# Per-head output of an mLSTM mixer: tokens on the partitions and transposed back, or channels on the partitions all the way

## The chip, the cores and the metric

The kernel runs on one core of one Trainium2 chip. The metric is the time of one execution on the device in microseconds (us); the number given is the median of the runs.

## What is computed

Two layers of a decoder over 512 prompt tokens and 8 sample tokens, all in float32. Each layer projects the input (`w_in`), runs three mixers side by side (causal pooling, mLSTM with four heads of width 128, a spatial-gating MLP), projects back (`w_out`), and then runs a dense or a mixture-of-experts SwiGLU. The change touches the prompt part of the mLSTM heads only. For one head, with the weights `wts[t,s]` of earlier tokens `s` in the sum of token `t`:

```python
num = einsum('btsh,bshv->bthv', wts, v)          # 512 tokens x 128 channels
den = sum(wts, axis=2)                           # one number a token
h   = num / maximum(abs(den), exp(-m_t))[..., None]
hm  = rms_norm(h, mlstm_norm_w)                  # mean of squares over the 128 channels
y_m = sigmoid(o) * hm
```

Both kernels use that the normalisation makes the division unnecessary: the result is `num * w / sqrt(mean(num^2) + EPS * max(|den|, exp(-m))^2)`.

## The kernel before

Activations lie with channels on the 128 partitions and tokens along the free axis. A weight matrix is streamed in slabs of 128 output channels. For each slab TensorE runs 48 matmuls: 8 blocks of the contraction, two halves of 260 tokens, three products of split operands (`slab`, `mm` at L750). ScalarE makes the high part of the weights of a coming slab and VectorE the low part (`split`), and VectorE takes the finished slab out of PSUM into `z` (L2027).

The input projection of a layer has 22 slabs, n = 0 to 21. Behind slab n each engine runs `mixers(L, n)`, a schedule written out by hand: a step of head h stands at n = 5+3h, 6+3h, 7+3h and 8+3h (`head_of`). So every engine does its part of the heads between two slabs, in program order, and the engines meet at semaphores.

- Step 5 (n = 5+3h): TensorE transposes V and K of the head to token rows (L916, L918) and spreads a row of gate values over the partitions (`pick`, a matmul over 4 partitions). ScalarE copies these out (`vtok`, `ktok`) and makes `E`.
- Step 6: TensorE computes K-Q scores into four pieces; VectorE multiplies them into `E`, which then holds the weights `wts` with source tokens on the partitions (piece i: 512, 384, 256 and 128 columns). A transpose of 8 columns for the sample tokens stands between them (L930).
- Step 7: TensorE forms `num` and `den`. Ten 128x128 blocks of `E` are the stationary operand and `vtok` with a column of ones (129 columns) the moving one, so tokens come out on the partitions (L941). Then four matmuls `kw` x `vtok` give the new state and, for h > 0, eight one-column matmuls read the sample state (`read_state`). VectorE and ScalarE make the per-token factor from `den` and the squares (L1933 to L1944, L1467 to L1471), and VectorE scales `num` by it (L1945).
- Step 8: TensorE transposes the head back, four times 128x128 (L903), and ScalarE copies it into `z`, scaled by the norm weight (L1445). VectorE updates the sample state of the head (L1955 to L1958), which `read_state` of the next step 7 needs, and for the last head (n = 17) that of n = 18 (L955).

Float32 matmuls stand in the trace as two records each, float32 transposes as one.

Of the kernel before, what the change touches and what calls it, by code (L numbers as in the profile page):

```python
# [26 lines left out]
ACT = mybir.ActivationFunctionType  # L27
ALU = mybir.AluOpType
# [65 lines left out]
C_ID, C_BLK, C_TRI, C_ONE, C_MEAN, C_MEANH, C_INVW, C_RC, C_VAL = 0, 128, 256, 384, 385, 386, 387, 389, 421  # L94
NCONST = C_VAL + 5


def build(nc, A, O):
    ctx = ExitStack()
    with ctx:  # L100
# [133 lines left out]
        tcol, a = view(ry, a, 2, TT * H)  # L234
        den, a = view(ry, a, TT)
        dneg, a = view(ry, a, TT)
        rms, a = view(ry, a, TT)
# [29 lines left out]

        acol = tcol[:, 0].rearrange("p (i h) -> p i h", h=H)
        em_col = tcol[:, 1].rearrange("p (a b h) -> p a b h", b=2, h=H)

        def pairs(ap):
            return ap.rearrange("p (a b) -> p a b", b=2)

        def by_rows(h):

            return z[:, Z_K + 3 * h, 0:SEQ].rearrange("p (a b d) -> p a b d", b=2, d=P)
# [67 lines left out]
        def two(ap):  # L344
# [8 lines left out]
        nd = aux[:, 2:4, 0:2 * (P + 1)].rearrange("p a (b c) -> p a b c", c=P + 1)  # L353
# [32 lines left out]
        nd_ready, nd_den, sq_then_rms, ms_ok, h_row, kw_ready, c_ready, c_ev, c_out = (  # L386
            sem(s) for s in ("nd_ready", "nd_den", "sq_then_rms", "ms_ok", "h_row", "kw_ready", "c_ready", "c_ev", "c_out"))
        hm, hr, hy2 = (sem(s) for s in ("hm", "hr", "hy2"))
# [141 lines left out]
        def _(pool):  # L530
# [29 lines left out]
            for L in range(DEPTH):  # L560
# [120 lines left out]
                for h in range(H - 1):  # L681
                    pool.wait_ge(sig_o, H * L + h + 1)
                    pool.wait_ge(hr, H * L + h + 1)
                    at = z[:, Z_O + h, 0:SEQ]
                    pool.tensor_tensor(at, z[:, Z_Q + 3 * h, 0:SEQ], at, ALU.mult).then_inc(hy2, 1)
# [62 lines left out]
        def _(pe):  # L748
# [137 lines left out]
            def mixers(L, n):  # L886

                if n == 4:
                    pe.wait_ge(gate_em, L + 1)
                    for i in range(TT):  # L890
                        nc.tensor.transpose(aux[:, 2, i * H:(i + 1) * H], rows[:, R_A, i * P:(i + 1) * P], ident[0:H, 0:H])
                    for i in range(TT):
                        nc.tensor.transpose(aux[:, 2, (TT + i) * H:(TT + i + 1) * H], rows[:, R_EM, i * P:(i + 1) * P], ident[0:H, 0:H])
                    mm(aux[:, 2, 2 * TT * H:2 * TT * H + 3 * H * NB], const[0:H, C_ONE:C_ONE + 1].to_broadcast([H, P]),
                       rows[:, R_F, 0:3 * H * NB]).then_inc(acol_t, 1)

                h = head_of(n, 8)
                if h is not None:
                    hn = H * L + h
                    pe.wait_ge(w_ready, TT * (hn + 1))  # L900
                    pe.wait_ge(h_row, hn + 1)
                    for t in range(TT):
                        last = nc.tensor.transpose(aux[:, 0, t * P:(t + 1) * P], z[:, Z_K + 3 * h, t * P:(t + 1) * P], ident)  # L903
                    last.then_inc(hm, 1)

                h = head_of(n, 5)
                if h is not None:
                    hn = H * L + h
                    z_in(pe, L, Z_V + 3 * h)
                    z_in(pe, L, Z_K + 3 * h)  # L910
                    if hn:
                        pe.wait_ge(c_ev, hn)
                        pe.wait_ge(h_row, hn)
                    pe.wait_ge(acol_ok, L + 1)
                    for i in range(TT):
                        nc.tensor.transpose(aux[:, 1, i * P:(i + 1) * P], z[:, Z_V + 3 * h, i * P:(i + 1) * P], ident)  # L916
                    for i in range(TT):
                        last = nc.tensor.transpose(aux[:, 2, i * P:(i + 1) * P], z[:, Z_K + 3 * h, i * P:(i + 1) * P], ident)  # L918
                    last.then_inc(kv_t, 1)
                    mm(aux[:, 3, :], pick(H, h), rows[:, R_G, 0:SEQ]).then_inc(gb_ready, 1)  # L920
# [13 lines left out]
                if h is not None:  # L934
                    hn = H * L + h
                    pe.wait_ge(e_ready, TT * (hn + 1))
                    for t in range(TT):
                        pe.wait_ge(w_ready, TT * hn + max(t, 1) + 1)
                        for i in range(t + 1):
                            at = E_AT[i] + (t - i) * P  # L940
                            last = mm(nd[:, t // 2, t % 2], E[:, at:at + P], vtok[:, i, :], i == 0, i == t)  # L941
                    last.then_inc(nd_ready, 1)
                    pe.wait_ge(kw_ready, TT * (hn + 1))
                    for i in range(TT):
                        last = mm(aux[:, 1, 0:P + 1], kw[:, i], vtok[:, i, :], i == 0, i == TT - 1)
                    last.then_inc(c_ready, 1)
                    if h:
                        read_state(L, h - 1, aux[:, 1, 132:140])
                    if h == H - 1:
                        pe.wait_ge(st_k, L + 1)  # L950
                        mm(aux[:, 1, 144:144 + H * NB], bcol(C_ONE), qn.rearrange("p h b -> p (h b)")).then_inc(st_den, 1)

                if n == 18:
                    pe.wait_ge(hr, H * (L + 1))
                    read_state(L, H - 1, aux[:, 0, 0:NB])  # L955
                    pe.wait_ge(g_sq, 2 * L + 2)
                    pe.wait_ge(c_ev, H * (L + 1))
                    for j in range(2):
                        mm(aux[:, 1 + j, :], blk, gr[:, j, 0:SEQ])
                        last = mm(aux[:, 3, NB * j:NB * (j + 1)], blk, gr[:, j, SEQ:TOK])  # L960
                    last.then_inc(g_mean, 1)
# [343 lines left out]
        def _(act):  # L1305
# [107 lines left out]
            def mixers(L, n):  # L1413
# [23 lines left out]
                if n == 4:  # L1437
                    act.wait_ge(acol_t, L + 1)
                    cp(tcol[:, :, :], aux[:, 2, 0:2 * TT * H].rearrange("p (r n) -> p r n", r=2))
                    cp(dcs[:, :, :, :], aux[:, 2, 2 * TT * H:2 * TT * H + 3 * H * NB].rearrange("p (h r b) -> p h r b", r=3, b=NB)).then_inc(acol_ok, 1)  # L1440

                h = head_of(n, 8)
                if h is not None:
                    act.wait_ge(hm, H * L + h + 1)
                    cp(z[:, Z_Q + 3 * h, 0:SEQ], aux[:, 0, :], scale=cols[:, 84 + 4 * L + h:85 + 4 * L + h]).then_inc(hr, 1)  # L1445
# [18 lines left out]
                if h is not None:  # L1464
                    hn = H * L + h
                    act.wait_ge(nd_den, hn + 1)
                    nc.scalar.activation(by_rows(h), nd[:, :, :, 0:P], ACT.Square).then_inc(sq_then_rms, 1)  # L1467
                    act.wait_ge(ms_ok, hn + 1)
                    nc.scalar.activation(rms[:, :], rms[:, :], ACT.Ln)
                    act.drain()  # L1470
                    nc.scalar.activation(rms[:, :], rms[:, :], ACT.Exp, scale=-0.5).then_inc(sq_then_rms, 1)  # L1471
# [5 lines left out]
                    if h:  # L1477
                        act.wait_ge(cq_done, H * L + h)
                        cp(numS[:, h - 1, :], aux[:, 1, 132:140])
                    if h == H - 1:  # L1480
                        cp(dS[:, :, :], aux[:, 1, 144:144 + H * NB].rearrange("p (h b) -> p h b", b=NB)).then_inc(st_d, 1)
                    cp(Cout[:, :], aux[:, 1, 0:P + 1]).then_inc(c_ev, 1)
# [343 lines left out]
        def _(dve):  # L1826
# [59 lines left out]
            def mixers(L, n):  # L1886
# [43 lines left out]
                if h is not None:  # L1930
                    hn = H * L + h
                    dve.wait_ge(nd_ready, hn + 1)
                    nc.vector.tensor_copy(pairs(den), nd[:, :, :, P]).then_inc(nd_den, 1)  # L1933
                    dve.drain()
                    stt(pairs(dneg), pairs(den), -1.0, em_col[:, :, :, h], ALU.mult, ALU.max)
                    dve.drain()
                    tt(den[:, :], den[:, :], dneg[:, :], ALU.max)
                    dve.drain()
                    stt(den[:, :], den[:, :], EPS, den[:, :], ALU.mult, ALU.mult)
                    dve.wait_ge(sq_then_rms, 2 * hn + 1)  # L1940
                    nc.vector.tensor_reduce(rms[:, :], z[:, Z_K + 3 * h, 0:SEQ].rearrange("p (t d) -> p t d", d=P), AXX, ALU.add)
                    dve.drain()
                    stt(rms[:, :], rms[:, :], 1.0 / DH, den[:, :], ALU.mult, ALU.add).then_inc(ms_ok, 1)
                    dve.wait_ge(sq_then_rms, 2 * hn + 2)  # L1944
                    tt(by_rows(h), nd[:, :, :, 0:P], rms[:, :].rearrange("p (a b c) -> p a b c", b=2, c=1).to_broadcast([P, 2, 2, P]),  # L1945
                       ALU.mult).then_inc(h_row, 1)

                h = head_of(n, 8)
                if h is not None:
                    hn = H * L + h  # L1950
                    dve.wait_ge(ct_in, 16 * (hn + 1))
# [53 lines left out]
            for L in range(DEPTH):  # L2005
# [27 lines left out]
                dve.wait_ge(hr, H * (L + 1))  # L2033
# [423 lines left out]
```

## Time and profile before

| | |
|---|---|
| median of 3 runs | 1693.99 us (1691.41 to 1694.36) |
| profiled execution, its own time | 1693.99 us |
| its span, first to last instruction | 1692.3 us |
| mean granted TensorE clock | 0.978 of full |
| TensorE busy (matmul) | 1629.4 us, 96% |
| VectorE, ScalarE, GpSimd busy | 697.8, 558.5, 249.9 us |

The profiled execution took as long as the median, and 1.7 us of it lie outside its span. Busy time of TensorE is modelled from starts and ends that overlap; what a group costs in a full queue is read from the start of its first instruction to the start of what follows.

### The profile page before, as it was taken

The numbers are of one execution on the slowest core, as the hardware profiler recorded it, in microseconds if no ns is written. First come the engines' busy times: TensorE is split into PE (matmuls) and PEld (weight loads), VectorE is DVE, ScalarE is ACT, GpSimd is POOL, SyncE is SP. The second block draws the span as 40 slices with busy tenths as digits, with TensorE's granted clock in tenths as the row PEclk, the third lists the DMA queues.
The fourth block names the chain that finished last, engine by engine and source line by source line (L and its number), as shares of the span: only waits on it lengthen the run. The fifth ranks groups of instructions, "written<-read, shape, count | busy, mean of one in ns | idle before, by whom it ended". The sixth has DMA issues, their size and how long they took to land. (4 is left out here: it accounts for less than half of the span.)

```text
span 1692.3 us, 29795 instructions
## 1 busy us (share of the span) xinstructions
PE 1629.4 (96%) x12582; PEld 1534.0 (91%) x12582; DVE 697.8 (41%) x1071; ACT 558.5 (33%) x950; POOL 249.9 (15%) x323
## 2 busy tenths in 40 slices
PE   7999999999999997989999989999999999999988
PEld 6999998999999996989999869898898989989978
DVE  3564635443244434555555351413314133142355
ACT  5232644222122324343226341413313133131252
POOL 5662301000000002116421030000000000002010
PEclk9999999999999999999999969999999999999999
DMA  5355452232233321413452426787787877879112
GB/s 175 89 85 136 133 179 62 88 94 101 80 89 98 110 77 51 123 58 90 116 108 96 162 100 205 247 272 279 224 298 243 278 277 227 294 237 357 69 52 89
DMA packets 73064, 260.03 MB, mean 154 GB/s; under 512 B 10152, under 2 KB 10672, under 8 KB 72928
## 3 DMA queue, kind: packets, MB, share of 16 engines
q1 hardware_dynamic: 59760, 219.51, 40.1%
q0 software_dynamic: 13184, 38.79, 8.1%
q8 instruction: 91, 1.49, 0.4%
q14 instruction: 29, 0.24, 0.1%
HBM read 237.19 MB, written 21.31 MB: 153 GB/s over the span
## 5 line engine op out<-in xcount | busy, mean ns | idle before, releaser
L750 PE MATMUL lin<-h_hi,whi 128*128 128x260 f32 x1616 | 430.5, 288 | 23.8 <-DVE h_lo L1831 23.6
L750 PE MATMUL lin<-h_lo,whi 128*128 128x260 f32 x1616 | 422.5, 283 | 0.0
L750 PEld LDWEIGHTS lin<-h_hi,whi 128*128 128x128 f32 x1616 | 306.7, 190 | 34.2 <-issue 28.3
L750 PE MATMUL lin<-h_hi,wlo 128*128 128x260 f32 x1616 | 326.4, 284 | 0.0
L750 PEld LDWEIGHTS lin<-h_lo,whi 128*128 128x128 f32 x1616 | 306.3, 190 | 0.3
L750 PE MATMUL lin<-zreg,wreg 128*128 128x160 f32 x2048 | 284.3, 301 | 1.7 <-issue 1.7
L750 PEld LDWEIGHTS lin<-zreg,wreg 128*128 128x128 f32 x2048 | 280.7, 191 | 4.8 <-issue 4.7
L750 PEld LDWEIGHTS lin<-h_hi,wlo 128*128 128x128 f32 x1616 | 249.9, 189 | 0.0
L1828 DVE TENSOR_TENSOR wlo<-wreg,whi 128x1024 fp32r<-128x1024 f32 (+1 forms) x140 | 182.3, 1304 | 86.6 <-ACT whi L1307 86.6
L1307 ACT ACTIVATE whi<-wreg 128x1024 fp32r<-128x1024 f32 (+1 forms) x140 | 151.6, 1089 | 72.2 <-DMA wreg<-in_ffn_w_down 26.7
L1828 DVE TENSOR_TENSOR region_b<-zreg,lin 128x160 f32<-128x160 f32 x88 | 28.3, 321 | 321.0 <-PE lin L750 321.0
L1668 ACT ACTIVATE zreg<-lin 128x160 f32<-128x160 f32 x88 | 26.6, 303 | 313.8 <-PE lin L750 313.8
L1828 DVE TENSOR_TENSOR zreg<-lin,zreg 128x520 f32<-128x520 f32 x79 | 55.1, 697 | 151.3 <-PE lin L750 145.8
L558 POOL TENSOR_TENSOR x<-x,zreg 128x520 f32<-128x520 f32 x16 | 27.0, 1685 | 575.8 <-DVE zreg L1831 575.8
L750 PE MATMUL lin<-zreg,ring_more 128*128 128x160 f32 x768 | 108.9, 302 | 0.0
L750 PEld LDWEIGHTS lin<-zreg,ring_more 128*128 128x128 f32 x768 | 106.9, 192 | 0.0
L750 PE MATMUL aux<-dw,whi 128*128 128x512 f32 x308 | 101.5, 400 | 0.0
L750 PE MATMUL lin<-gu_hi,whi 128*128 128x260 f32 x352 | 92.0, 283 | 0.0
L750 PE MATMUL lin<-gu_lo,whi 128*128 128x260 f32 x352 | 91.9, 282 | 0.0
L1828 DVE TENSOR_TENSOR dw<-wreg,dw 128x1024 fp32r<-128x1024 f32 x56 | 67.9, 1222 | 23.6 <-PE aux L750 21.6
L725 POOL DMA_DIRECT2D yslot<-zreg x7 | 3.9, 561 | 486.8 <-DVE ys L2162 486.8
L1828 DVE TENSOR_TENSOR zreg<-zreg,lin 128x520 f32<-128x520 f32 x30 | 20.9, 697 | 123.6 <-PE lin L750 122.2
(349 smaller groups left out, 2446.3 us busy)
## 6 DMA issues: line engine op xcount, KB each, us to landing
wreg<-in_moe_w_gate SPq DMA_DIRECT2D x64, 512.0 KB, 5.2
wreg<-in_moe_w_up SPq DMA_DIRECT2D x64, 512.0 KB, 5.9
wreg<-in_moe_w_down SPq DMA_DIRECT2D x56, 512.0 KB, 4.5
wreg<-in_w_in_slabs SPq DMA_DIRECT2D x44, 512.0 KB, 4.1
ring_more<-in_moe_w_gate SPq DMA_DIRECT2D x24, 512.0 KB, 4.6
ring_more<-in_moe_w_up SPq DMA_DIRECT2D x24, 512.0 KB, 4.5
wreg<-in_ffn_w_gate SPq DMA_DIRECT2D x22, 512.0 KB, 3.5
wreg<-in_ffn_w_up SPq DMA_DIRECT2D x22, 512.0 KB, 3.5
```

The lines of the kernel that those rows point to most:

```text
L558: pool.tensor_tensor(x[:, c], x[:, c], ut[:, 1], ALU.add).then_inc(x_pool, 1)
L725: pool.dma_start(yslot[e * CAP:e * CAP + P, :], ys0).then_inc(y_stored, 16)
L750: return nc.tensor.matmul(out, lhsT, rhs, start=start, stop=stop)
L1307: return nc.scalar.activation(out, in_, ACT.Copy, **k)
L1668: nc.scalar.activation(sg2[:, i % 2], lin[:, (e * 2 * FCH + 2 * i) % 4, 0:CAP], ACT.Silu).then_inc(act_out, 1)
L1828: return nc.vector.tensor_tensor(out, a, b, op)
```

## The change

`num` is formed with channels on the partitions: `vtok` is the stationary operand and a whole piece of `E` the moving one. A second matmul on each piece, with a stationary operand of 4 columns (ones in column h, else zeros, from the new constants at C_SEL), gives `den` as a row on partition h of four. The factor then needs the mean of squares over the partitions: two matmuls of 512 columns, one with the constant 1/128 on the squares and one that adds the row `EPS * max(...)^2` by `pick`. ScalarE takes the inverse root of all 128x512 of it, and VectorE multiplies. The transposes back, and the four transposes of the rows R_EM at n = 4 (L893), are gone.

```diff
 # TensorE, n == 4
-                    for i in range(TT):
-                        nc.tensor.transpose(aux[:, 2, (TT + i) * H:(TT + i + 1) * H], rows[:, R_EM, i * P:(i + 1) * P], ident[0:H, 0:H])
 # TensorE, step 8
+                    pe.wait_ge(nd_ev, hn + 1)
                     pe.wait_ge(w_ready, TT * (hn + 1))
-                    pe.wait_ge(h_row, hn + 1)
-                    for t in range(TT):
-                        last = nc.tensor.transpose(aux[:, 0, t * P:(t + 1) * P], z[:, Z_K + 3 * h, t * P:(t + 1) * P], ident)
-                    last.then_inc(hm, 1)
+                    mm(aux[:, 0, :], bcol(C_MEANH), z[:, Z_K + 3 * h, 0:SEQ], True, False)
+                    pe.wait_ge(ed_ok, hn + 1)
+                    mm(aux[:, 0, :], pick(H, h), rows[:, R_IG, 0:SEQ], False, True).then_inc(hm, 1)
 # TensorE, step 7
-                    for t in range(TT):
-                        pe.wait_ge(w_ready, TT * hn + max(t, 1) + 1)
-                        for i in range(t + 1):
-                            at = E_AT[i] + (t - i) * P
-                            last = mm(nd[:, t // 2, t % 2], E[:, at:at + P], vtok[:, i, :], i == 0, i == t)
+                    for i in range(TT):
+                        pe.wait_ge(w_ready, TT * hn + i + 1)
+                        w = E[:, E_AT[i]:E_AT[i] + SEQ - i * P]
+                        mm(aux[:, 3, i * P:SEQ], vtok[:, i, 0:P], w, i == 0, i == TT - 1)
+                        last = mm(aux[0:H, 1, i * P:SEQ], const[:, C_SEL + H * h:C_SEL + H * h + H], w, i == 0, i == TT - 1)
                     last.then_inc(nd_ready, 1)
 ...
 # ScalarE, step 8
-                    cp(z[:, Z_Q + 3 * h, 0:SEQ], aux[:, 0, :], scale=cols[:, 84 + 4 * L + h:85 + 4 * L + h]).then_inc(hr, 1)
+                    nc.scalar.activation(z[:, Z_K + 3 * h, 0:SEQ], aux[:, 0, :], ACT.Ln)
+                    act.drain()
+                    nc.scalar.activation(z[:, Z_K + 3 * h, 0:SEQ], z[:, Z_K + 3 * h, 0:SEQ], ACT.Exp, scale=-0.5).then_inc(hr, 1)
 # ScalarE, step 7
-                    act.wait_ge(nd_den, hn + 1)
-                    nc.scalar.activation(by_rows(h), nd[:, :, :, 0:P], ACT.Square).then_inc(sq_then_rms, 1)
-                    act.wait_ge(ms_ok, hn + 1)
-                    nc.scalar.activation(rms[:, :], rms[:, :], ACT.Ln)
-                    act.drain()
-                    nc.scalar.activation(rms[:, :], rms[:, :], ACT.Exp, scale=-0.5).then_inc(sq_then_rms, 1)
+                    act.wait_ge(nd_ready, hn + 1)
+                    cp(z[:, Z_Q + 3 * h, 0:SEQ], aux[:, 3, :])
+                    nc.scalar.activation(z[:, Z_K + 3 * h, 0:SEQ], aux[:, 3, :], ACT.Square).then_inc(nd_ev, 1)
+                    act.wait_ge(den_max, hn + 1)
+                    nc.scalar.activation(rows[:, R_IG, 0:SEQ], rows[:, R_IG, 0:SEQ], ACT.Square, scale=EPS ** 0.5).then_inc(ed_ok, 1)
 # VectorE, step 7: eight instructions (L1933 to L1945) become
+                    stt(rows[:, R_IG, 0:SEQ], aux[0:H, 1, :], -1.0, rows[:, R_EM, 0:SEQ], ALU.mult, ALU.max)
                     dve.drain()
+                    tt(rows[:, R_IG, 0:SEQ], rows[:, R_IG, 0:SEQ], aux[0:H, 1, :], ALU.max).then_inc(den_max, 1)
 # VectorE, step 8, ahead of the update of the sample state
+                    dve.wait_ge(hr, hn + 1)
+                    zq = z[:, Z_Q + 3 * h, 0:SEQ]
+                    stt(zq, zq, cols[:, 84 + 4 * L + h:85 + 4 * L + h], z[:, Z_K + 3 * h, 0:SEQ], ALU.mult, ALU.mult).then_inc(hy, 1)
 # GpSimd waits for hy in place of hr; 16 more constants a partition (C_SEL)
```

The state matmuls of step 7 and `read_state` write PSUM bank 2 of `aux` instead of bank 1. At steps 5 and 18 TensorE also waits for `nd_ev` and `den_max`, no longer for `h_row`.

## Rows read from the trace of the kernel before

**Rows 1.** The page: busy time of the engines over the span.

```profile
PE 1629.4 (96%) x12582; PEld 1534.0 (91%) x12582; DVE 697.8 (41%) x1071; ACT 558.5 (33%) x950; POOL 249.9 (15%) x323
```

**Rows 2.** Busy time in two windows, the input projection of each layer.

```profile
core 0: us, PE busy (x) PEld busy (x) DVE busy (x) ACT busy (x) POOL busy (x), PEclk, DMA share, GB/s
33.00:200.00 167.00, 167.00 (x1338) 157.31 (x1337) 88.08 (x139) 58.85 (x112) 71.86 (x90) 1.00 0.44 97
745.00:912.00 167.00, 167.00 (x1338) 157.32 (x1337) 87.95 (x139) 58.88 (x112) 70.65 (x88) 1.00 0.39 97
```

**Rows 3.** Timeline, step 7 of head 1: start, duration, engine, line, operation.

```profile
103.43 3.29 PE L750 MATMUL aux<-region_y 128*128 128x129 f32 x28
106.55 1.84 PE L750 MATMUL aux<-zreg,region_b 128*128 128x1 f32 x16
```

**Rows 4.** Timeline of TensorE, step 6 of head 0 and the slab behind it.

```profile
70.27 1.67 PE L750 MATMUL aux<-zreg 128*128 128x512 f32 x4
71.78 0.27 PE L930 MATMUL aux<-const,zreg 128*8 128x128 f32 x1
71.89 0.82 PE L750 MATMUL aux<-zreg 128*128 128x256 f32 x4
72.46 0.36 PE L750 MATMUL lin<-h_hi,whi 128*128 128x260 f32 x1
72.66 0.28 PE L750 MATMUL lin<-h_lo,whi 128*128 128x260 f32 x1
```

**Rows 5.** Timeline, steps 8 and 5 behind slab 8, and the next slab.

```profile
87.13 0.60 PE L903 MATMUL aux<-const,zreg 128*128 128x128 f32 x4
87.57 0.60 PE L916 MATMUL aux<-const,zreg 128*128 128x128 f32 x4
88.00 0.60 PE L918 MATMUL aux<-const,zreg 128*128 128x128 f32 x4
88.53 1.12 PE L750 MATMUL aux<-rows,const 4*128 4x512 f32 x2
89.58 0.39 PE L750 MATMUL lin<-h_hi,whi 128*128 128x260 f32 x1
89.81 0.28 PE L750 MATMUL lin<-h_lo,whi 128*128 128x260 f32 x1
```

**Rows 6.** Timeline, a group on 32 columns of the array, and what follows it.

```profile
664.02 0.43 PE L750 MATMUL aux<-zreg,const 128*32 128x130 f32 x8 [1.39 <-DVE h_lo L1831]
664.38 0.39 PE L750 MATMUL lin<-p_hi,whi 128*128 128x260 f32 x1
664.60 0.28 PE L750 MATMUL lin<-p_lo,whi 128*128 128x260 f32 x1
```

**Rows 7.** Timeline, full-width matmuls followed at once by 32-column ones.

```profile
1073.78 0.40 PE L750 MATMUL aux<-dw,wlo 128*128 128x512 f32 x1
1074.01 0.62 PE L750 MATMUL aux<-dw,whi 128*128 128x512 f32 x2
1074.57 1.94 PE L750 MATMUL lin<-wreg,region_b 128*32 128x256 f32 x32
```

**Rows 8.** Timeline, the transposes of R_EM at n = 4 and what follows.

```profile
55.93 0.38 PE L893 MATMUL aux<-const,rows 4*128 4x4 f32 x4
56.18 0.43 PE L750 MATMUL aux<-rows,const 4*128 4x96 f32 x2
```

**Rows 9.** Timelines of TensorE, VectorE and ScalarE, steps 7, 8 and 18.

```profile
87.95 3.45 DVE L1828 TENSOR_TENSOR region_b<-region_b,region_y 128x1024 f32<-128x1024 f32 x2
...
108.16 0.69 DVE L1828 TENSOR_TENSOR zreg<-aux,region_y 128x512 f32<-128x512 f32 x1 [0.55 <-ACT region_y L1471]
...
114.07 0.60 PE L903 MATMUL aux<-const,zreg 128*128 128x128 f32 x4
...
168.21 0.60 PE L903 MATMUL aux<-const,zreg 128*128 128x128 f32 x4
...
169.03 2.35 DVE L1828 TENSOR_TENSOR region_b<-region_b,region_y 128x1024 f32<-128x1024 f32 x2
171.45 1.23 DVE L1828 TENSOR_TENSOR region_b<-region_b 128x1024 f32<-128x1024 f32 x1
...
174.41 1.84 PE L750 MATMUL aux<-zreg,region_b 128*128 128x1 f32 x16
...
178.45 1.27 ACT L1495 ACTIVATE region_y<-aux,epsc 128x512 f32<-128x512 f32 x2 [1.69 <-PE aux L750]
```

More of the change, by code:

```diff
@@ L92 @@
 R_F, R_IG, R_M, R_EM, R_G, R_A = range(6)
-C_ID, C_BLK, C_TRI, C_ONE, C_MEAN, C_MEANH, C_INVW, C_RC, C_VAL = 0, 128, 256, 384, 385, 386, 387, 389, 421
-NCONST = C_VAL + 5
+C_ID, C_BLK, C_TRI, C_ONE, C_MEAN, C_MEANH, C_INVW, C_RC, C_VAL, C_SEL = 0, 128, 256, 384, 385, 386, 387, 389, 421, 426
+NCONST = C_SEL + H * H
 def build(nc, A, O):
@@ L233, in build @@
         Cout, a = view(ry, a, 129)
[L234 to L237, printed above, removed]
+        acol, a = view(ry, a, TT, H)
         kws, a = view(ry, a, H, NB)
@@ L266, in build @@
         yrow_b, a = view(ra, 5 * DM, 2, DM)
[L268 to L276, printed above, removed]
         def yrow(t):
@@ L352, in build @@
         aux = ctx.enter_context(nc.psum_tensor("aux", [P, 4, 512], f32))
-        nd = aux[:, 2:4, 0:2 * (P + 1)].rearrange("p a (b c) -> p a b c", c=P + 1)
         staged = [sem(f"staged{n}") for n in range(4)]
@@ L385, in build @@
             sem(s) for s in ("kv_t", "kv_ev", "gb_ready", "e_ready", "e_mask", "s_ready", "w_ready"))
-        nd_ready, nd_den, sq_then_rms, ms_ok, h_row, kw_ready, c_ready, c_ev, c_out = (
-            sem(s) for s in ("nd_ready", "nd_den", "sq_then_rms", "ms_ok", "h_row", "kw_ready", "c_ready", "c_ev", "c_out"))
-        hm, hr, hy2 = (sem(s) for s in ("hm", "hr", "hy2"))
+        nd_ready, nd_ev, den_max, ed_ok, kw_ready, c_ready, c_ev, c_out = (
+            sem(s) for s in ("nd_ready", "nd_ev", "den_max", "ed_ok", "kw_ready", "c_ready", "c_ev", "c_out"))
+        hm, hr, hy, hy2 = (sem(s) for s in ("hm", "hr", "hy", "hy2"))
         sig_o, y_hi_ok, y_ok = sem("sig_o"), sem("y_hi_ok"), sem("y_ok")
@@ L682, in _ @@
                     pool.wait_ge(sig_o, H * L + h + 1)
-                    pool.wait_ge(hr, H * L + h + 1)
+                    pool.wait_ge(hy, H * L + h + 1)
                     at = z[:, Z_O + h, 0:SEQ]
@@ L891, in mixers @@
                         nc.tensor.transpose(aux[:, 2, i * H:(i + 1) * H], rows[:, R_A, i * P:(i + 1) * P], ident[0:H, 0:H])
-                    for i in range(TT):
-                        nc.tensor.transpose(aux[:, 2, (TT + i) * H:(TT + i + 1) * H], rows[:, R_EM, i * P:(i + 1) * P], ident[0:H, 0:H])
-                    mm(aux[:, 2, 2 * TT * H:2 * TT * H + 3 * H * NB], const[0:H, C_ONE:C_ONE + 1].to_broadcast([H, P]),
+                    mm(aux[:, 2, TT * H:TT * H + 3 * H * NB], const[0:H, C_ONE:C_ONE + 1].to_broadcast([H, P]),
                        rows[:, R_F, 0:3 * H * NB]).then_inc(acol_t, 1)
@@ L911, in mixers @@
                     if hn:
+                        pe.wait_ge(den_max, hn)
                         pe.wait_ge(c_ev, hn)
-                        pe.wait_ge(h_row, hn)
+                        pe.wait_ge(nd_ev, hn)
                     pe.wait_ge(acol_ok, L + 1)
@@ L944, in mixers @@
                     for i in range(TT):
-                        last = mm(aux[:, 1, 0:P + 1], kw[:, i], vtok[:, i, :], i == 0, i == TT - 1)
+                        last = mm(aux[:, 2, 0:P + 1], kw[:, i], vtok[:, i, :], i == 0, i == TT - 1)
                     last.then_inc(c_ready, 1)
                     if h:
-                        read_state(L, h - 1, aux[:, 1, 132:140])
+                        read_state(L, h - 1, aux[:, 2, 132:140])
                     if h == H - 1:
                         pe.wait_ge(st_k, L + 1)
-                        mm(aux[:, 1, 144:144 + H * NB], bcol(C_ONE), qn.rearrange("p h b -> p (h b)")).then_inc(st_den, 1)
+                        mm(aux[:, 2, 144:144 + H * NB], bcol(C_ONE), qn.rearrange("p h b -> p (h b)")).then_inc(st_den, 1)
                 if n == 18:
@@ L955, in mixers @@
                     read_state(L, H - 1, aux[:, 0, 0:NB])
+                    pe.wait_ge(nd_ev, H * (L + 1))
                     pe.wait_ge(g_sq, 2 * L + 2)
+                    pe.wait_ge(den_max, H * (L + 1))
                     pe.wait_ge(c_ev, H * (L + 1))
@@ L1438, in mixers @@
                     act.wait_ge(acol_t, L + 1)
-                    cp(tcol[:, :, :], aux[:, 2, 0:2 * TT * H].rearrange("p (r n) -> p r n", r=2))
-                    cp(dcs[:, :, :, :], aux[:, 2, 2 * TT * H:2 * TT * H + 3 * H * NB].rearrange("p (h r b) -> p h r b", r=3, b=NB)).then_inc(acol_ok, 1)
+                    cp(acol[:, :, :], aux[:, 2, 0:TT * H].rearrange("p (i h) -> p i h", h=H))
+                    cp(dcs[:, :, :, :], aux[:, 2, TT * H:TT * H + 3 * H * NB].rearrange("p (h r b) -> p h r b", r=3, b=NB)).then_inc(acol_ok, 1)
                 h = head_of(n, 8)
@@ L1478, in mixers @@
                         act.wait_ge(cq_done, H * L + h)
-                        cp(numS[:, h - 1, :], aux[:, 1, 132:140])
+                        cp(numS[:, h - 1, :], aux[:, 2, 132:140])
                     if h == H - 1:
-                        cp(dS[:, :, :], aux[:, 1, 144:144 + H * NB].rearrange("p (h b) -> p h b", b=NB)).then_inc(st_d, 1)
-                    cp(Cout[:, :], aux[:, 1, 0:P + 1]).then_inc(c_ev, 1)
+                        cp(dS[:, :, :], aux[:, 2, 144:144 + H * NB].rearrange("p (h b) -> p h b", b=NB)).then_inc(st_d, 1)
+                    cp(Cout[:, :], aux[:, 2, 0:P + 1]).then_inc(c_ev, 1)
                 if n == 17:
@@ L1932, in mixers @@
                     dve.wait_ge(nd_ready, hn + 1)
-                    nc.vector.tensor_copy(pairs(den), nd[:, :, :, P]).then_inc(nd_den, 1)
+                    if hn:
+                        dve.wait_ge(hm, hn)
+                    stt(rows[:, R_IG, 0:SEQ], aux[0:H, 1, :], -1.0, rows[:, R_EM, 0:SEQ], ALU.mult, ALU.max)
                     dve.drain()
[L1935 to L1946, printed above, removed]
+                    tt(rows[:, R_IG, 0:SEQ], rows[:, R_IG, 0:SEQ], aux[0:H, 1, :], ALU.max).then_inc(den_max, 1)
                 h = head_of(n, 8)
@@ L2032, in _ @@
                 tt(z[:, n, SEQ:TOK], z[:, n, SEQ:TOK], numS[:, H - 1, :], ALU.mult).then_inc(st_y, 1)
-                dve.wait_ge(hr, H * (L + 1))
                 dve.wait_ge(hy2, H * L + H - 1)
@@ L2389 @@
     const[:, C_VAL:C_VAL + TT], const[:NB, C_VAL + TT] = 1, 1
+    for h in range(H):
+        const[:, C_SEL + H * h + h] = 1
     for g, w in enumerate(WINDOWS):
```

## The prediction, made before the changed kernel ran

> **What bounds the kernel now.** I read three views. The page's first part says that TensorE is busy 96% of the span and VectorE 41% [rows 1]. That is a mean over stages, so the second view is the busy time in two windows, one in the input projection of each layer, where all of the change lies. There TensorE is busy 167.00 of 167.00 us, in both layers, at full granted clock, while VectorE has 88 and ScalarE 59 of 167 [rows 2]. No wait for another engine opens a gap in it. So in this stage time is what TensorE has to stream, and an instruction added to TensorE adds its time, unless it falls into a gap, and there is none. The third view is the timeline around one head, read from start to start. The stage after this one begins when the last slab is out, so what the stage gains or loses is passed on.
>
> **The prices, from rows.**
>
> Columns: in step 6 two float32 matmuls of 512 and 384 columns stand as four records, and 1.51 us pass from 70.27 to 71.78 [rows 4]. That is 2 x 896 columns, 0.843 ns a column and pass. The two of 256 and 128 columns take 71.89 to 72.46, with 0.08 more in the first step of the slab (72.46 to 72.66 is 0.20, where slab steps take 0.12): 0.65 us for 2 x 384 columns, the same rate. Matrices loaded cost nothing beside this, they come in under the streaming.
>
> Step 7, removed: the ten matmuls are 20 of the 28 records between 103.43 and 106.55 [rows 3]. 3.12 / 28 = 0.1114 us each, x 20 = 2.23 us.
>
> Step 7, added: four `num` matmuls over 512 + 384 + 256 + 128 = 1280 columns, two passes: 2 x 1280 x 0.843 ns = 2.16 us. The four `den` matmuls stream the same 1280 columns for four result rows: another 2.16 us. The stationary operand of 4 columns doesn't shorten a stream.
>
> Step 8, removed: four transposes, 87.13 to 87.57 = 0.44 us [rows 5].
>
> Step 8, added: two matmuls of 512 columns, 2 x 2 x 512 x 0.843 ns = 1.73 us.
>
> Switches: the `pick` matmul of step 5 works on 4 partitions (4*128). The four transposes ahead of it take 0.53 instead of 0.43 us, its two passes 1.05 instead of 0.86, and the first slab step 0.23 instead of 0.12 [rows 5]: 0.10 + 0.19 + 0.11 = 0.40 us for going into that shape and out again. I take 0.39. The new `pick` of step 8 pays it once.
>
> The `den` matmuls are 128*4, and no such matmul is in the trace. Two rows are near, and they disagree. A matmul on 32 columns (128*32) pays: the last two full-width matmuls ahead of one take 0.56 us for two where one takes 0.23, so 0.09 to go in [rows 7]; eight records that run four at a time take 0.36 us, where two times 0.11 would do, and the slab step behind takes 0.22 instead of 0.12, so some 0.24 to stay and leave [rows 6]. Together 0.3. But the transpose of 8 columns (128*8, L930) pays nothing: 0.11 us from its start to the next [rows 4]. The bounds are 0 and the 0.39 of the 4-partition case, for each of the four in-and-out pairs that a head has, since `num` and `den` alternate. I take 0.31, because the `den` instruction is a matmul like the first and not a transpose: 4 x 0.31 = 1.24 us a head.
>
> The Trainium skill, "TensorEngine Tiling (Array Packing)", Key Properties, says that a change of tiling mode drains TensorE, while a change of tile within a mode doesn't. This speaks against a change that alternates 128-column and 4-column operands; by this rule with the pauses of the 32-column rows the sum is the one below, by the L930 row alone it is 9.9 us less. The trace agrees with the rule for the matmuls (0.3 and 0.4 us a pair) and shows no pause at the transpose.
>
> At n = 4 four transposes go, 55.93 to 56.18 = 0.25 us a layer [rows 8]. The 16 constants more in the first load are 64 bytes a partition, and nothing.
>
> **What the other engines do.** All of this has to hide under a TensorE that never waits.
>
> Step 7: ScalarE copies and squares 128x512 from PSUM, about 0.63 each by the 1.27 for two [rows 9], and squares a row of 4x512; VectorE makes two passes over 4x512, at most 0.69 each by the 128x512 row. `nd_ev` and `ed_ok` are there some 2.2 us after `nd_ready`. Behind it TensorE still has four state matmuls, for h > 0 `read_state`, and a slab. Before, VectorE was through at 108.85, and TensorE came to step 8 at 114.07 [rows 9]: 5 us of cover, and the new chain isn't longer. If it were, step 8 would stand still and all slabs behind it.
>
> Step 8: ScalarE now has Ln and Exp where it had one copy, 0.65 us more; the copies of V and K and the four `E` pieces queue behind them. But TensorE comes to them 1.7 us later itself, and then has a slab of 5.8 us. The wait for `hr` is new for VectorE. Behind it stand the update of the sample state, the split of the slab after next and the emptying of a slab. In middle heads `read_state` needs the update only at the next step 7, two slabs away. The last head is tight. Count from T, the end of slab 17 (168.21). TensorE is out of step 8 at T + 2.1, Ln and Exp end at T + 3.5, the multiply at T + 4.2, and the update (2.35 + 0.07 + 1.23 = 3.65 us [rows 9]) at T + 7.9. Before, the state was read at 174.41, 6.20 after T with 0.44 of transposes, so the slab takes 5.8; now TensorE arrives at T + 2.1 + 5.8 = T + 7.9. The wait is 0 to 0.2 us. I take 0.
>
> **The sum.** Step 7: 2.16 + 2.16 + 1.24 - 2.23 = +3.33. Step 8: 1.73 + 0.39 - 0.44 = +1.68. A head: +5.01, eight heads: +40.1. Less 2 x 0.25: +39.6. The profiled execution took 1693.99 us, the median of the runs: 1693.99 + 39.6 = 1733.6 us.
>
> **The rivals.**
>
> (a) The 4-column matmuls don't switch the array, as L930 doesn't: 8 x 1.24 = 9.9 us less, 1723.7 us. The L930 row speaks for it, the 32-column rows against it.
>
> (b) The last head's update comes late. The same two multiplies took 3.45 us at 87.95, when GpSimd worked beside them, against 2.35 [rows 9]. Then TensorE waits 1.1 to 1.3 us at n = 18 in each layer, and the time is 1736 us. Against it: GpSimd had nothing to do there before.
>
> (c) Nothing changes: TensorE's added work falls into time in which it only seems busy. Then 1694 us. 167.00 of 167.00 in both layers and steps of exactly 0.12 us through the slabs speak against it.
>
> (d) Faster: TensorE's time here goes by stationary operands loaded, not by columns. Before, a head has 20 + 4 passes in these two places, now 16 + 4; at 0.1114 us each, 4 fewer are -0.45 us, x 8 and with the transposes of n = 4: -4.1, so 1690 us. It decides if a new pass costs under 24 x 0.11 / 20 = 0.13 us in the mean. The 20 new passes of a head stream 2 x 3584 columns, 358 each in the mean, and a pass of 448 in the mean took 0.38 us [rows 4]. So this is nearly excluded.
>
> **How the numbers follow.** Forecast 0.62 (its own range 1730 to 1737, from 0.2 to 0.39 us a pair and a wait of up to 0.2); (a) 0.22; (b) 0.09; (c) 0.02; (d) 0.02; something that costs more than all this, 0.03. The range takes in (a) and (b), with 2 us for the spread of 3 us that the runs before show: 1721 to 1739 us. About 0.2%, 3.4 us, is what a measurement of this kernel can tell from no change. Faster by more: 0.02. Within: 0.02. Slower: 0.96.
>
> **What would show it.** TensorE stays at 100% in the input projections, and both get longer by 20 us. From the first `num` record to the first `kw` record 5.6 us instead of 2.2; from the mean matmul of step 8 to the first transpose of step 5, 2.1 instead of 0.44. If (a) holds, the former is 4.3. A wait of TensorE for the state update at n = 18 would show (b). The stages behind should be as long as before. I am wrong if a pass over `E` for 4 columns costs less than for 128, or if TensorE waits for ScalarE or VectorE at step 8.

## The result, and the profile after

The changed kernel took 1735.7 us (median of 4 runs, 1732.4 to 1737.2) against 1694.2 us for the kernel before on the same chip: 41.5 us more, a ratio of 1.0239 (95% interval 1.0222 to 1.0255). In a second set of runs (e8 below) it was 1733.1 against 1693.0, 40.2 us more, 1.0234 (1.0220 to 1.0248). All 25 executions of it recorded with the first set lie between 1729.6 and 1738.6 us, with a median of 1734.1. The execution that was profiled has a span of 1728.8 us, 36.5 over that of before, and so lies at the low end. The forecast was 1733.6.

The page, for [rows 1]:

```profile
PE 1667.8 (96%) x12542; PEld 1529.4 (88%) x12542; DVE 692.5 (40%) x1039; ACT 568.1 (33%) x958; POOL 254.1 (15%) x323
```

TensorE has 38.4 us more of busy time and 40 records fewer. VectorE has less, ScalarE 9.6 us more.

Two views find the place. Busy time in windows of the two input projections, for [rows 2]; the columns are the same:

```profile
33.00:220.00 187.00, 186.88 (x1320) 155.21 (x1319) 84.92 (x125) 63.59 (x117) 74.60 (x91) 1.00 0.37 87
765.00:952.00 187.00, 187.00 (x1310) 155.51 (x1310) 85.68 (x123) 63.47 (x116) 72.62 (x88) 0.99 0.39 87
```

TensorE is still full, in a window 20 us longer. The granted clock (`PEclk`, third number from the end) is 0.99 in the second window; a later row says why. The ends of the stage are the first gate matmul and the first matmul of the output projection. First the kernel before, then the changed one, both layers:

```profile
26.62 0.47 PE L750 MATMUL aux<-h_hi,gwh 128*128 128x260 f32 x1
201.12 0.36 PE L750 MATMUL lin<-y_hi,whi 128*128 128x260 f32 x1
738.58 0.78 PE L750 MATMUL aux<-h_hi,gwh 128*128 128x260 f32 x1
913.52 0.36 PE L750 MATMUL lin<-y_hi,whi 128*128 128x260 f32 x1
```

```profile
26.02 0.47 PE L736 MATMUL aux<-h_hi,gwh 128*128 128x260 f32 x1
219.96 0.36 PE L736 MATMUL lin<-y_hi,whi 128*128 128x260 f32 x1
757.87 0.78 PE L736 MATMUL aux<-h_hi,gwh 128*128 128x260 f32 x1
953.84 0.36 PE L736 MATMUL lin<-y_hi,whi 128*128 128x260 f32 x1
```

174.5 became 193.9 (+19.4), and 174.9 became 196.0 (+21.0). Everything between them is 537.5 and 537.9. So 40.5 us are in the two input projections. Behind the second one this execution gives 3.8 us back (778.7 us before, 775.0 after, to the last instruction), 3.5 of them at the end of the expert stage. One part of that can be seen: the chain's wait for the gathered rows was 11.2 us before and 9.35 after, in a part of the kernel that the change doesn't touch:

```profile
1552.64 11.20 DMA region_y<-yslot,idxg
```

```profile
1592.39 9.35 DMA region_y<-yslot,idxg
```

Step 7 of head 1 in the timeline of TensorE, changed kernel, for [rows 3]:

```profile
107.43 1.02 PE L736 MATMUL aux<-region_y 128*128 128x512 f32 x2
108.38 1.02 PE L736 MATMUL aux<-region_y,const 128*4 128x512 f32 x2
109.33 0.91 PE L736 MATMUL aux<-region_y 128*128 128x384 f32 x2
110.17 0.81 PE L736 MATMUL aux<-region_y,const 128*4 128x384 f32 x2
110.91 0.70 PE L736 MATMUL aux<-region_y 128*128 128x256 f32 x2
111.54 0.59 PE L736 MATMUL aux<-region_y,const 128*4 128x256 f32 x2
112.07 0.49 PE L736 MATMUL aux<-region_y 128*128 128x128 f32 x2
112.48 0.38 PE L736 MATMUL aux<-region_y,const 128*4 128x128 f32 x2
112.80 1.16 PE L736 MATMUL aux<-region_y 128*128 128x129 f32 x8
113.79 1.84 PE L736 MATMUL aux<-zreg,region_b 128*128 128x1 f32 x16
```

From start to start: `num` over 512 columns takes 0.95 where the rate of [rows 4] gives 0.86, `num` over 384 takes 0.84 for 0.65, the 4-column matmul over 384 takes 0.74. The step lasts 5.37 us, and the state matmuls behind it 0.99 where eight records took 0.89. The 5.37 us and the 0.10 that the state matmuls lose are 5.47. Of this 4.32 is the streaming of `num` and `den`, and 1.15 are the switches, 0.29 for each of four pairs.

Steps 8 and 5 behind it, for [rows 5]:

```profile
121.35 1.02 PE L736 MATMUL aux<-zreg,const 128*128 128x512 f32 x2
122.30 1.12 PE L736 MATMUL aux<-rows,const 4*128 4x512 f32 x2
123.35 0.66 PE L901 MATMUL aux<-const,zreg 128*128 128x128 f32 x4
123.84 0.60 PE L903 MATMUL aux<-const,zreg 128*128 128x128 f32 x4
```

121.35 to 123.35 is 2.00 us, and the first four transposes take 0.49 instead of 0.44.

One more thing is in the second layer. The window 854 to 862, in which step 8 of head 1 and step 5 of head 2 end, has TensorE busy for all 8.00 us at a granted clock of 0.79, and the slab in it shows why:

```profile
854.00:862.00 8.00, 8.00 (x36) 5.63 (x35) 5.39 (x6) 4.82 (x9) 3.24 (x4) 0.79 0.59 120
```

```profile
857.81 0.47 PE L736 MATMUL lin<-h_hi,whi 128*128 128x260 f32 x1
858.08 0.42 PE L736 MATMUL lin<-h_lo,whi 128*128 128x260 f32 x1
858.30 0.42 PE L736 MATMUL lin<-h_hi,whi 128*128 128x260 f32 x1
```

The records start 0.22 us apart instead of 0.12: for 3.4 us from 858.0 the granted clock is at the lower of its two levels, 1.2 GHz. The slab takes 7.37 us where its neighbours take 5.85. No wait stands ahead of it.

The last head, for [rows 9]. VectorE, and TensorE's read of the sample state:

```profile
188.68 0.75 DVE L1819 SCALAR_TENSOR_TENSOR zreg<-zreg,cols 128x512 f32<-128x512 f32 x1 [2.54 <-ACT zreg L1434]
189.35 2.36 DVE L1816 TENSOR_TENSOR region_b<-region_b,region_y 128x1024 f32<-128x1024 f32 x2
191.78 1.23 DVE L1816 TENSOR_TENSOR region_b<-region_b 128x1024 f32<-128x1024 f32 x1
```

```profile
193.16 1.92 PE L736 MATMUL aux<-zreg,region_b 128*128 128x1 f32 x16
194.94 0.68 PE L736 MATMUL aux<-region_y,const 128*128 128x512 f32 x1
```

The update ends at 193.01, and the read starts at 193.16 and takes 1.78 instead of 1.70.

### The profile page after: what moved, and what is told of

Same layout as the page of the kernel before. It is cut to its first block and busy times, and to the rows that moved or that the text cites. A ratio compares the mean times of both kernels' runs of the same rounds, so it can differ in the third digit from the quotient of the medians.

```text
span 1728.8 us, 29681 instructions
## 1 busy us (share of the span) xinstructions
PE 1667.8 (96%) x12542; PEld 1529.4 (88%) x12542; DVE 692.5 (40%) x1039; ACT 568.1 (33%) x958; POOL 254.1 (15%) x323
## 5 line engine op out<-in xcount | busy, mean ns | idle before, releaser
L736 PE MATMUL lin<-gu_hi,wlo 128*128 128x260 f32 x352 | 71.1, 283 | 0.0
```

Source lines behind the costliest of these rows:

```text
L736: return nc.tensor.matmul(out, lhsT, rhs, start=start, stop=stop)
```

## The experiments

All times are over the kernel before, measured beside each run on the same chip; the changed kernel stands at +41.5 and +40.2. e1 to e4 ran on one chip, e5 to e8 on a second and e9 to e11 on a third. "Stage" is the length from the first gate matmul to the output projection, layer 0 and layer 1.

**e1: the den matmuls with 128 columns of ones.** Same columns streamed, no narrow shape.

```diff
-                        last = mm(aux[0:H, 1, i * P:SEQ], const[:, C_SEL + H * h:C_SEL + H * h + H], w, i == 0, i == TT - 1)
+                        last = mm(aux[:, 1, i * P:SEQ], bcol(C_ONE), w, i == 0, i == TT - 1)
```

> Edit: the den matmuls take a stationary operand of 128 columns of ones and write all partitions of the bank, so same columns streamed, no 4-column shape. Theory of the prediction (TensorE time is columns streamed plus a fixed price for going in and out of a narrow shape; the changed kernel's profile shows step 7 at 5.36 us where 4.32 are streaming, so 1.04 us of switches a head): step 7 falls from 5.36 to 4.3 us, all heads together 8.3 us, so the time is 8.3 us under the changed kernel, some 31.5 to 33 us over the kernel before. Rival 'a float32 pass costs what it costs, the extra tenth is its first-record price and not the shape': no change. Rival 'TensorE waits for the other engines somewhere': under 2 us of change.

1721.7 us, +28.9; ratio 1.0170 (1.0155 to 1.0184). Stage 189.3 and 189.7. TensorE in step 7 of head 1:

```profile
107.34 1.02 PE L736 MATMUL aux<-region_y 128*128 128x512 f32 x2
108.20 1.02 PE L736 MATMUL aux<-region_y,const 128*128 128x512 f32 x2
109.06 0.81 PE L736 MATMUL aux<-region_y 128*128 128x384 f32 x2
109.70 0.81 PE L736 MATMUL aux<-region_y,const 128*128 128x384 f32 x2
110.35 0.59 PE L736 MATMUL aux<-region_y 128*128 128x256 f32 x2
110.78 0.59 PE L736 MATMUL aux<-region_y,const 128*128 128x256 f32 x2
111.21 0.38 PE L736 MATMUL aux<-region_y 128*128 128x128 f32 x2
111.43 0.39 PE L736 MATMUL aux<-region_y,const 128*128 128x128 f32 x2
111.66 1.06 PE L736 MATMUL aux<-region_y 128*128 128x129 f32 x8
```

The step is 4.32 us, to a hundredth the streaming of 2 x 2560 columns. A matmul for 128 result rows costs less than one for 4. The stage is 4.6 us shorter in layer 0 (193.9 to 189.3), 1.15 a head. Over eight heads this makes 9.2 us, where 8.3 were expected: the 1.04 a head had left out the 0.10 that the state matmuls lose. The time fell by still more, by 11 to 13 us, to below the 31.5 to 33 expected. Part of the rest is the clock: in this profile it doesn't fall in either stage, where in the changed kernel it falls once or twice, at 1.5 us each.

**e2: the four num matmuls first, then the four den matmuls.** One pair of switches instead of four.

```diff
                         mm(aux[:, 3, i * P:SEQ], vtok[:, i, 0:P], w, i == 0, i == TT - 1)
+                    for i in range(TT):
+                        w = E[:, E_AT[i]:E_AT[i] + SEQ - i * P]
                         last = mm(aux[0:H, 1, i * P:SEQ], const[:, C_SEL + H * h:C_SEL + H * h + H], w, i == 0, i == TT - 1)
```

> Edit: the same 8 matmuls of step 7, but the four num matmuls first and the four den matmuls behind them, so one in-and-out pair instead of four. Theory of the prediction: three of four pairs go, 3 x 0.26 = 0.78 us a head, step 7 at 4.6 us, 6.2 us less in all. Rival 'the 4-column matmul itself is dear (its small weight load can't run ahead), not the change of shape': step 7 stays at 5.3 us and the time where it is.

1723.4 us, +30.6; ratio 1.0183 (1.0168 to 1.0199). Stage 190.5 and 190.9, 3.5 us less in layer 0, three of four pairs at 0.29 in four heads.

```profile
107.16 2.32 PE L736 MATMUL aux<-region_y 128*128 128x512 f32 x8
109.41 2.32 PE L736 MATMUL aux<-region_y,const 128*4 128x512 f32 x8
111.66 1.16 PE L736 MATMUL aux<-region_y 128*128 128x129 f32 x8
```

4.50 us for the step and 0.11 behind it: 0.29 of switches, one pair. So it is the change of shape that costs, and the narrow matmul itself runs at the common rate. The two stages make 6.9 us where 6.2 were expected; the time fell by 10 to 11. This profile has no fall of the clock either, which is 1.5 to 3.0 us of the rest; what is left, at most 2.5 us, is within the scatter of the runs.

**e3: no den matmuls.** `den` is left out; VectorE reads what an earlier step left in its place.

```diff
-                        mm(aux[:, 3, i * P:SEQ], vtok[:, i, 0:P], w, i == 0, i == TT - 1)
-                        last = mm(aux[0:H, 1, i * P:SEQ], const[:, C_SEL + H * h:C_SEL + H * h + H], w, i == 0, i == TT - 1)
+                        last = mm(aux[:, 3, i * P:SEQ], vtok[:, i, 0:P], w, i == 0, i == TT - 1)
```

> Edit: the den matmuls are left out (VectorE reads what an earlier step left in the bank, so the max term is wrong). Theory: step 7 at 2.16 us plus nothing for switches, 3.2 us a head less, 25.6 us under the changed kernel, 14 to 15 us over the kernel before. Rival 'the added time is waits for ScalarE and VectorE': these still do all their work, so under 5 us of change.

1708.6 us, +15.8; ratio 1.0090 (1.0075 to 1.0106). Stage 182.2 and 182.7, with one fall of the clock in each. Against a profile of the changed kernel with one fall in each (e8: 195.5 and 195.9) this is 26.6 us less over both layers, 3.32 a head, where 2.16 + 1.15 make 3.31. The time is 24 to 26 us under the changed kernel, as expected. ScalarE and VectorE did all they did before, so what the `den` matmuls cost is not waiting for them.

**e4: no pick in step 8.** The EPS term is left out.

```diff
-                    mm(aux[:, 0, :], bcol(C_MEANH), z[:, Z_K + 3 * h, 0:SEQ], True, False)
                     pe.wait_ge(ed_ok, hn + 1)
-                    mm(aux[:, 0, :], pick(H, h), rows[:, R_IG, 0:SEQ], False, True).then_inc(hm, 1)
+                    mm(aux[:, 0, :], bcol(C_MEANH), z[:, Z_K + 3 * h, 0:SEQ], True, True).then_inc(hm, 1)
```

> Edit: the 4-partition matmul of step 8 that adds EPS*max^2 is left out, the mean matmul stays. Theory: 0.86 us of streaming and 0.33 of switching a head, 1.2 us, 9.5 us in all under the changed kernel. Rival 'only the columns count, the shape doesn't': 0.86 x 8 = 6.9 us. Rival 'waits': no change.

1724.3 us, +31.5; ratio 1.0191 (1.0175 to 1.0206). Stage 189.4 and 189.7, 4.5 us less in layer 0, 1.13 a head. The time is 9 to 10 us less than the changed kernel's. This is near the 9.5 expected; 6.9 for columns alone is too little for the stage (9.3 us in both layers, after 1.5 us for the clock in layer 1).

**e5: Exp alone in step 8.** Ln is left out of the factor.

```diff
-                    nc.scalar.activation(z[:, Z_K + 3 * h, 0:SEQ], aux[:, 0, :], ACT.Ln)
-                    act.drain()
-                    nc.scalar.activation(z[:, Z_K + 3 * h, 0:SEQ], z[:, Z_K + 3 * h, 0:SEQ], ACT.Exp, scale=-0.5).then_inc(hr, 1)
+                    nc.scalar.activation(z[:, Z_K + 3 * h, 0:SEQ], aux[:, 0, :], ACT.Exp, scale=-0.5).then_inc(hr, 1)
```

> Edit: in step 8 ScalarE's Ln over 128x512 and the drain behind it are left out, Exp reads PSUM itself (so the factor is wrong); the chain to VectorE's multiply gets 0.7 us shorter in each head. Theory (all of that chain lies under TensorE, except some 0.15 us at n = 18 of each layer): at most 0.3 us less than the changed kernel, which took 1735.7 and 41.5 us over the kernel before; so no change that can be measured. Rival 'a part of the 40 us is TensorE waiting for ScalarE and VectorE at step 8': 0.7 x 8 = 5.6 us less.

1733.1 us, +40.2; ratio 1.0244 (1.0228 to 1.0260); the changed kernel beside it (e8) is at 1733.1. ScalarE and VectorE in step 8 are covered. At n = 18 the read of the state takes 1.70 us instead of 1.78, and the slab ahead of it 5.84 instead of 5.91: these 0.15 us a layer are all that the chain costs.

**e6: the pick of step 8 twice.**

```diff
+                    mm(aux[:, 0, :], pick(H, h), rows[:, R_IG, 0:SEQ], False, False)
                     mm(aux[:, 0, :], pick(H, h), rows[:, R_IG, 0:SEQ], False, True).then_inc(hm, 1)
```

> Edit: the 4-partition matmul of step 8 is issued twice in a row (the term counts double). Theory: only its streaming is added, the switch is paid already: 0.86 us a head, 6.9 us over the changed kernel. Rival 'each 4-partition matmul pays its own 0.33': 9.5 us. On the clock: in the profiles so far the granted clock fell in the input projection only at the end of a stretch of steps 8 and 5 that lasts 4.07 us (858.0 in the changed kernel; 121.4 and 841.7 without the den matmuls), and never where it lasts 2.45 or 3 us. If that stretch is the cause, it lasts 4.9 us here and the clock falls in more of the six such stretches, 1.5 us each time, so the time comes out above the sum, by up to 9 us.

1752.1 us, +59.2, 19.0 over the changed kernel; ratio 1.0346 (1.0330 to 1.0362). The two picks take 1.91 us where one took 1.05: 0.86, streaming alone.

```profile
91.72 1.98 PE L736 MATMUL aux<-rows,const 4*128 4x512 f32 x4
93.63 0.66 PE L902 MATMUL aux<-const,zreg 128*128 128x128 f32 x4
```

That is 6.9 us. Most of the rest is the clock, 0.97 in the windows of both stages with TensorE busy throughout:

```profile
33.00:230.00 197.00, 197.00 (x1334) 163.55 (x1333) 84.90 (x125) 63.44 (x116) 73.92 (x90) 0.97 0.35 83
775.00:975.00 200.00, 199.80 (x1354) 165.97 (x1353) 90.40 (x129) 66.86 (x122) 72.61 (x88) 0.97 0.36 84
```

The granted clock fell eight times for 3.4 us: in each layer behind all three places where step 8 of one head and step 5 of the next stand together, and behind step 7 of the last head. The falls behind step 7 of the last head were not expected. Stage 203.5 and 203.8: without 4 x 1.5 us each 197.5 and 197.8, 3.6 and 3.3 over the changed kernel without its falls, where the streaming makes 3.4. Of the 19.0 us, 6.9 + 6 or 7 more falls x 1.5 make 16 to 17; where the other 2 to 3 us are isn't shown. The stages behind, which scatter by 6 us from profile to profile, can hold them: from layer 1's output projection to the end they take 780.2 us here and 778.3 in e8.

**e7: step 8 in one pass.** On top of e1 the squares and the EPS row are written rounded.

```diff
-                    mm(aux[:, 0, :], bcol(C_MEANH), z[:, Z_K + 3 * h, 0:SEQ], True, False)
+                    mm(aux[:, 0, :], conr[:, H:H + 1].to_broadcast([P, P]), zr[:, Z_K + 3 * h, 0:SEQ], True, False)
                     pe.wait_ge(ed_ok, hn + 1)
-                    mm(aux[:, 0, :], pick(H, h), rows[:, R_IG, 0:SEQ], False, True).then_inc(hm, 1)
+                    mm(aux[:, 0, :], conr[0:H, h:h + 1].to_broadcast([H, P]), rows_r[:, R_IG, 0:SEQ], False, True).then_inc(hm, 1)
```

(`zr`, `rows_r` and `conr` are float32r names for the same memory and a few constants.)

> Edit: on top of the wide den matmuls, the squares and the row EPS*max^2 are written in the rounded one-pass type and the two matmuls of step 8 run in one pass at one column a cycle. Theory: 1024 columns take 0.43 us where they took 1.73, step 8 falls by 1.3 us a head, 10.4 us under the kernel with wide den matmuls (1721.7, 28.9 over before), so 18 to 19 us over the kernel before. Rival 'the price is a fixed one for each matmul': under 2 us.

1710.9 us, +17.9; ratio 1.0111 (1.0095 to 1.0126). Stage 184.3 and 184.8, together 9.9 us less than in e1.

```profile
119.19 0.40 PE L741 MATMUL aux<-zr,conr 128*128 128x512 f32 x1
119.51 0.49 PE L741 MATMUL aux<-rows_r,conr 4*128 4x512 f32 x1
119.93 0.66 PE L906 MATMUL aux<-const,zreg 128*128 128x128 f32 x4
```

Step 8 takes 0.74 us instead of 2.00. The price went with passes and columns, not with matmuls. This is the fastest form of the new layout that ran, and it is 17.9 us behind the old one.

**e8 to e11: the clock, in four more profiles.** e8 and e11 are the changed kernel, e9 the kernel before, e10 is e1 again.

> The changed kernel once more, on one chip with the three others. 39 to 42 us over the kernel before. If the fall of the granted clock behind steps 8 and 5 is by chance of its timing, this profile has none or others than the one at 858.0, and the input projection of a layer without it lasts 1.5 us less (193.9 against 196.0 us, from the gate matmuls to the output projection).

> The kernel before once more, for its clock. Its longest stretch without a slab in the input projections is 4.83 to 5.05 us, half of it 129-column matmuls; steps 8 and 5 take 2.45. Theory 'the clock falls only behind the longer float32 and narrow stretches of the changed kernel': no fall of the granted clock between 33 and 200 us and between 745 and 912 us. Rival 'it falls there by chance in any kernel': one or two of 3.4 us.

> The kernel with wide den matmuls once more, for its clock. Its step 8 and 5 stretch is that of the changed kernel, 4.07 us, its step 7 stretch is 1 us shorter. If the former is enough, about as many falls as in the changed kernel (0 to 2 in a profile); if the narrow den matmuls are needed, none, as in its first profile.

> The changed kernel a third time, for its clock: one or two falls of 3.4 us in the input projections, each 1.5 us of time, at the end of a stretch without slab matmuls.

e8: 1733.1 us (5 runs, 1729.9 to 1735.2). The single runs: e9 1693.4, e10 1724.3, e11 1731.3, with 1689.8 for the kernel before beside them. The input projections of e9 and of e8 in windows:

```profile
33.00:200.00 167.00, 167.00 (x1338) 157.31 (x1338) 90.25 (x139) 58.88 (x112) 72.31 (x89) 1.00 0.42 97
745.00:912.00 167.00, 167.00 (x1337) 157.32 (x1337) 88.07 (x139) 58.89 (x112) 70.67 (x88) 1.00 0.38 97
```

```profile
33.00:220.00 187.00, 187.00 (x1309) 155.49 (x1308) 83.43 (x123) 63.45 (x116) 73.73 (x89) 0.99 0.36 87
765.00:952.00 187.00, 187.00 (x1309) 155.50 (x1308) 85.10 (x117) 63.45 (x116) 72.62 (x88) 0.99 0.37 87
```

Falls of the granted clock, each 3.4 us long, between the first slabs and the end of the input projections:

| kernel | layer 0 at | layer 1 at |
|---|---|---|
| before | none | none |
| before again (e9) | none | none |
| changed | none | 858.0 |
| changed again (e8) | 94.4 | 859.0 |
| changed, third (e11) | 94.0 | 858.6 |
| changed, no Ln (e5) | 180.4 | 859.7 |
| no den (e3) | 121.4 | 841.7 |
| pick twice (e6) | 96.0, 130.1, 164.3, 188.2 | 836.7, 870.8, 905.0, 928.9 |
| den wide (e1, e10) | none, none | none, none |
| den grouped (e2), no pick (e4), one pass (e7) | none | none |

Every fall in the table begins within 0.4 us of the end of one of two stretches between slabs: step 8 of one head with step 5 of the next, or step 7 of the last head, and TensorE was busy all through them. How often differs. The former lasts 2.45 us in the kernel before and 2.8 to 2.9 in e4 and e7, and none of these 24 stretches has a fall behind it. It lasts 4.07 us in the changed kernel, e1, e2, e3, e5 and e10, and 8 of these 48 have one. It lasts 4.93 us in e6, and all 6 have one. Step 7 of the last head lasts 8.29 us where the `den` matmuls are narrow and alternate (the changed kernel, e4, e5, e6), and 3 of these 12 have a fall behind them.

The expectation of e10 isn't settled: e1, e10 and e2 have no fall in 18 stretches of 4.07 us, which speaks for the alternating narrow `den` matmuls, but e3 has two in 6 without any, and so few can be chance. e8's expectation had two sides as well: the fall at 858 came back, in e8 and e11, and a second one at 94 came with it, also in both. The stages of e8 are 195.5 and 195.9: one fall adds some 1.5 us to the 193.9 of the first profile's layer 0.

## Why the prediction came out as it did

The time was 1735.7 and 1733.1 us where 1733.6 was forecast. The mechanism was right, and what the streams and switches cost was right to 0.8 us of 39.6. That the number came out within 2.1 us is in part luck, as a term was missing (point 7).

1. *TensorE has no gap in the stage, so its time is added in full.* Right: 186.88 and 187.00 of 187 us busy, 40.5 us in the two stages, 0.4 between them. e3 (less to stream, the other engines as before) and e5 (a shorter chain on ScalarE, TensorE as before) show it by experiment.
2. *0.843 ns a column and pass, also for a 4-column operand.* Right: e1's step is 4.32 us, and e2's four narrow matmuls last 2.25 us like the four wide ones ahead of them, each with 0.09 of a switch in it.
3. *0.31 us for each in-and-out pair, by the 32-column rows and not by L930.* Right in kind, 0.29 in size: step 7 and the first state matmul pay 1.15 for four. Rival (a) had none of it and fell with e1 and e2. The transpose of 8 columns pays nothing in the changed kernel either (0.11 us from its start to the next). The Trainium skill, "TensorEngine Tiling (Array Packing)", Key Properties, says that a change of tiling mode drains TensorE. The traces agree for the two kinds of matmul that were tested: a pause of 0.29 us for a group of 4 columns and of 0.33 us for one of 4 partitions.
4. *Step 8, +1.68.* 2.00 + 0.05 - 0.44 = +1.61. The 0.39 for the 4-partition shape was 0.06 too much: going in took 0.09 and the two passes 0.19 more, as in [rows 5], but what follows is four transposes, and they lost 0.05 where the slab step there lost 0.11.
5. *The last head's wait of 0 to 0.2 us.* 0.15 us a layer. Rival (b) didn't happen: the two multiplies took 2.36 us, with GpSimd idle.
6. *The sum.* A head: 5.37 + 0.10 - 2.23 = +3.24 and +1.61, 4.85; x 8, less 0.5, plus 0.3 is 38.6. The one stage of the changed kernel without a fall, layer 0 of the first profile, shows 19.4, which makes 38.8 for two. The forecast had 39.6.
7. *At full granted clock.* This step failed. [rows 2] show 1.00 for the old mix of instructions, and I carried that to the new one with no term for it. The clock fell once or twice in each of the three profiles of the changed kernel, 1.5 us each. With it the sum is 38.8 + 1.5 to 3.0 = 40.3 to 41.8, and 41.5 and 40.2 were measured. The times alone couldn't show this term, as runs of one kernel differ by up to 9 us; the stages in the profiles do. The term that I left out and the 0.8 us by which I had the others too large offset each other in part.
8. *Rivals (c) and (d).* Neither: (c) had no added time at all. e7 gives back 9.9 us in the stages with the same number of matmuls, by one pass in place of two and a faster one (0.32 us for the 512 columns of the mean, 0.09 of it for going into the other shape). (d) would have seen only 16 records fewer in a whole run, under 2 us.

What stays open: what exactly makes the clock fall. The longer stretches have more falls behind them, 0 of 24, 8 of 48 and 6 of 6, but e6 also added 4-partition matmuls, and no run separates these, the float32 streams, the transposes and the place in time. Whether the scatter of the stages behind (773.8 to 780.2 us from layer 1's output projection to the end in the 13 profiles, with nothing changed in them) has one cause wasn't tried. No version was found that beats the old layout: it gets `den` as column 129 of a matmul that it needs anyway, for under 1% of the stream, and its four transposes cost 0.44 us a head, where the new one streams 2.16 us for `den` and 1.73 us for the mean and the EPS row (together 0.74 us with the switch in e7).

## What to carry to other kernels

Where TensorE has no gap, price a change of layout in streamed columns times passes before anything else: a result of 4 rows costs the stream of its moving operand in full, and a sum that rides along as one more column of a needed matmul costs almost nothing. Don't alternate narrow and full shapes: group them, or pad the narrow operand to 128 columns, which was the faster of the two (9.2 us in the stages of this kernel, against 6.9) and needed no new constant. And a mix of instructions that hasn't run at full clock before needs a term for the clock, even with TensorE busy all the time.

## What the hardware showed that I had not expected

- The granted clock fell to 1.2 GHz for 3.4 us in a stretch with TensorE busy 8.00 of 8.00 us, behind mean, pick, eight transposes and pick, and three times behind step 7 of the last head. With the pick doubled it fell eight times in a run. Each fall cost 1.5 us. Two profiles of the old kernel have none in the same stages.
- The 4-column float32 matmul is slower than the 128-column one when they alternate, 0.29 us for each time in and out, and runs at the same rate in a group.
- The price of the 4-partition shape is paid once for a group: a second pick right behind the first added 0.86 us, its 1024 column passes, and nothing more.
